# Odd layer's input projection as three fp32r products of high and low parts, the low parts of the weights made alternately by VectorE and GpSimd

### What does this kernel compute?

```python
h = rmsnorm(x, od_mix_norm)
def odd_mixer(h, w_in, conv_c, conv_dn, A_log, dt_bias, dn_norm, w_out):
    c_b, c_c, c_x, dn_qkv, dn_z, dn_beta, dn_alpha = jnp.split(h @ w_in, ODD_SPLITS, axis=-1)  # 512, 512, 512, 1536, 512, 8, 8
    y_c = c_b * conv3_centred(c_c * c_x, conv_c)
    qkv = jax.nn.silu(conv3_centred(dn_qkv, conv_dn))
    q, k, v = (t.reshape(Bb, S, N_HEADS_D, HEAD_DIM_D).transpose(0, 2, 1, 3) for t in jnp.split(qkv, 3, axis=-1))
    q = l2norm(q) * HEAD_DIM_D ** -0.5
    k = l2norm(k)
    ...                                  # gated delta rule, output projection
x = x + odd_mixer(h, ...)
x = x + moe_swiglu(rmsnorm(x, od_ffn_norm), ...)   # 8 experts, top 2
```

### What does the change do?

The normed tokens of the odd layer's mixer are split into a high part `x_h` (ScalarE, all eight tiles) and a low part `x_l` (VectorE, all eight), where before ScalarE and VectorE wrote four f32 tiles each. Each weight chunk is handled in two halves of 128x2048 (t = 0 to 13). ScalarE copies the high part to one of four homes (`odd_hi`), VectorE subtracts it for even t (`odd_lo`), GpSimd for odd t, both in place in the ring; TensorE then forms three fp32r products for each f32 product of before. The 16 columns for beta and alpha are split likewise.

```diff
+        homes_o = [split[:, HALF * i:HALF * i + HALF] for i in (2 * NSTAGE, 1, 2, 3)]
+        def odd_piece(t):
+            s, _, cnt = where["od_in", t // 2]
+            v = slice(s * SLOT + HALF * (t % 2), s * SLOT + HALF * (t % 2) + HALF)
+            return (landed[s], cnt), v
 # GpSimd, before the odd layer's inversions
+                for t in range(1, 14, 2):
+                    _, v = odd_piece(t)
+                    pool.wait_ge(op_hi, t + 1)
+                    pool.tensor_tensor(ringr[:, v], ring[:, v], homes_o[t % NHOME].bitcast(F32), SUB).then_inc(op_lo[1], 1)
 # ScalarE
+                def odd_hi(t):
+                    (sem_, cnt), v = odd_piece(t)
+                    act.wait_ge(sem_, cnt)
+                    if t >= NHOME and t % 2:
+                        act.wait_ge(cv_ps, t - NHOME + 1)
+                    elif t >= NHOME:
+                        act.wait_ge(op_ps, (t - NHOME) // 2 + 1)
+                    elif t:
+                        act.wait_ge(pc_ps, len(pieces) - 4 + t)
+                    act.activation(homes_o[t % NHOME], ring[:, v], ACT.Copy).then_inc(op_hi, 1)
+                odd_hi(0)
+                odd_hi(1)
                 norm(2, "od_mix_norm")
+                odd_hi(2)
+                odd_hi(3)
...
                 def od_copies(m0, m1):
                     for m in range(m0, m1):
+                        if m + 4 < 14:
+                            odd_hi(m + 4)
                         act.wait_ge(cv_ps, m + 1)
 # VectorE
+                odd_lo(0)
                 residual(1)
                 norm(2, "od_mix_norm")
+                odd_lo(2)
...
                 last.then_inc(dve_step, 1)
+                odd_lo(4)
+                odd_lo(6)
                 dve.wait_ge(gc_ps, 1)
...
+                odd_lo(8)
                 dve.wait_ge(cv_sb, 6)
...
+                odd_lo(10)
                 od_conv(0, 4)
+                odd_lo(12)
                 od_conv(4, 6)
                 od_square(0)
                 od_conv(6, 8)
 # norm(2), ScalarE and VectorE
-                if ni == 1:
+                if ni in (1, 2):
                     for k in range(KT):
...
 # TensorE
+                pe.wait_ge(xl_rdy, 16)
                 for a in range(TT):
+                    t = slice(P * a, P * a + P)
                     for k in range(KT):
-                        last = pe.matmul(B[6][:, 16 * a:16 * a + 16], hT[:, k, P * a:P * a + P], ba_w[:, k, :],
-                                         start=(k == 0), stop=(k == KT - 1))
+                        last = three(B[6][:, 16 * a:16 * a + 16], x_h[:, k, t], x_l[:, k, t], bh[:, k, :], bl[:, k, :],
+                                     a == 0 and k == 0, k == KT - 1)
...
                 def od_in(n):
+                    for h in range(2):
+                        wh, wl = halves(n, h)          # waits for op_lo of t = 2n + h
+                        for f in range(4):
+                            m = 2 * n + f // 2
+                            if m >= 4 and h == 0 and f % 2 == 0:
+                                pe.wait_ge(cv_sb, m - 3)
+                            c = slice(P * f, P * f + P)
+                            for k in range(KT // 2):
+                                last = three(B[m % 4][:, SEQ * (f % 2):SEQ * (f % 2) + SEQ], wh[:, k, c], wl[:, k, c],
+                                             x_h[:, 4 * h + k, :], x_l[:, 4 * h + k, :],
+                                             h == 0 and f % 2 == 0 and k == 0, h == 1 and k == KT // 2 - 1)
+                            if h and f % 2:
+                                last.then_inc(cv_ps, 1)
+                        if h == 0:
+                            last.then_inc(op_ps, 1)
...
+                for h in range(2):
+                    wh, wl = halves(6, h)
+                    for a in range(TT):
+                        t = slice(P * a, P * a + P)
+                        for k in range(KT // 2):
+                            last = three(B[4 + a][:, :], x_h[:, 4 * h + k, t], x_l[:, 4 * h + k, t], wh[:, k, :],
+                                         wl[:, k, :], h == 0 and k == 0, h == 1 and k == KT // 2 - 1)
+                        if h:
+                            last.then_inc(z_ps, 1)
```

More of the change, by code:

```diff
@@ L125, in hybrid_trunk @@
         eps_col = sb("eps_col", [P, 2])
-        wsmall = sb("wsmall", [P, KT * 24])
+        with nc.sbuf_tensor("wsmall", [P, KT * 24], F32) as wsmall:
+            pass
+        wsmallr = sb("wsmallr", [P, KT * 24], F32R)
+        ba_hi = sb("ba_hi", [P, KT * 16], F32R)
         ba_w = wsmall[:, 0:KT * 16].rearrange("p (k n) -> p k n", k=KT)
@@ L361, in hybrid_trunk @@
         cv_ps = sem("cv_ps")
+        ba_hi_rdy = sem("ba_hi_rdy")
+        ba_lo_rdy = sem("ba_lo_rdy")
+        op_hi = sem("op_hi")
+        op_lo = [sem("op_lo_dve"), sem("op_lo_pool")]
+        op_ps = sem("op_ps")
         mask_rdy = sem("mask_rdy")
@@ L638, in norm @@
                         if k % 2:
-                            last.then_inc(xh_rdy if k < KT - 1 else hT_act, 1)
+                            last.then_inc(xh_rdy, 1)
                     return
@@ L775, in _ @@
             if UPTO >= 3:
+                def odd_hi(t):
[8 more added lines that the diff above has]
+                    act.activation(homes_o[t % NHOME], ring[:, v], ACT.Copy).then_inc(op_hi, 1)
+                act.wait_ge(wsmall_in, 16)
+                act.activation(ba_hi[:, :], wsmall[:, 0:KT * 16], ACT.Copy).then_inc(ba_hi_rdy, 1)
+                odd_hi(0)
+                odd_hi(1)
                 norm(2, "od_mix_norm")
+                odd_hi(2)
+                odd_hi(3)
                 act.wait_ge(ba_ps, 1)
@@ L924, in norm @@
                     dve.tensor_scalar(xn[:, a, :], x_sb[:, a, :], rstd[:, a:a + 1], None, MUL).then_inc(xn_rdy, 1)
-                if ni == 1:
+                if ni in (1, 2):
                     for k in range(KT):
[L927 to L930, removed]
+                        dve.wait_ge(xh_rdy, 4 * (ni - 1) + k // 2 + 1)
                         dve.scalar_tensor_tensor(x_l[:, k, :], B[k // 2][:, SEQ * (k % 2):SEQ * (k % 2) + SEQ],
                                                  cols[:, COL[name] + k:COL[name] + k + 1], x_h[:, k, :].bitcast(F32),
-                                                 MUL, SUB).then_inc(xl_rdy if k < KT - 1 else hT_dve, 1)
+                                                 MUL, SUB).then_inc(xl_rdy, 1)
                     return
+                done = 1 if ni == 0 else 2
                 for k in range(KT // 2, KT):
@@ L939, in norm @@
                 last.then_inc(hT_dve, 1)
-                dve.wait_ge(hT_dve, ni + 1)
-                dve.wait_ge(hT_act, ni + 1)
+                dve.wait_ge(hT_dve, done)
+                dve.wait_ge(hT_act, done)
             dve.memset(eps_col[:, 0:1], NORM_EPS)
@@ L1223, in _, with odd_lo @@
                                           SUB).then_inc(hf_lo, 1)
+                def odd_lo(t):
+                    _, v = odd_piece(t)
+                    dve.wait_ge(op_hi, t + 1)
+                    dve.tensor_tensor(ringr[:, v], ring[:, v], homes_o[t % NHOME].bitcast(F32), SUB).then_inc(op_lo[0], 1)
+                dve.wait_ge(ba_hi_rdy, 1)
+                dve.tensor_tensor(wsmallr[:, 0:KT * 16], wsmall[:, 0:KT * 16], ba_hi[:, :].bitcast(F32),
+                                  SUB).then_inc(ba_lo_rdy, 1)
+                odd_lo(0)
                 residual(1)
@@ L1490, in norm @@
                             last.then_inc(xnT_ps, 1)
-                if ni == 1:
+                if ni in (1, 2):
                     return
-                pe.wait_ge(hT_act, ni + 1)
-                pe.wait_ge(hT_dve, ni + 1)
+                done = 1 if ni == 0 else 2
+                pe.wait_ge(hT_act, done)
+                pe.wait_ge(hT_dve, done)
             pe.wait_ge(ident_rdy, 1)
@@ L1746, in _, with three @@
             out_projection(0, "ev_out")
+            def three(o, sh, sl, mh, ml, start, stop):
+                pe.matmul(o, sh, mh, start=start, stop=False, skip_group_check=True)
+                pe.matmul(o, sh, ml, start=False, stop=False, skip_group_check=True)
+                return pe.matmul(o, sl, mh, start=False, stop=stop, skip_group_check=True)
             if UPTO >= 2:
@@ L1750, in _ @@
                 pe.wait_ge(x_rdy, 4)
[L1752 to L1756, removed]
                 def ffn_in(n):
@@ L1764, in ffn_in @@
                         if n == 0:
[L1765 to L1768, removed]
+                            pe.wait_ge(xl_rdy, KT // 2 * (h + 1))
                         wh, wl = (v.rearrange("p (k n) -> p k n", k=KT // 2)
@@ L1807, in _ @@
                 norm(2)
-                pe.wait_ge(wsmall_in, 16)
+                pe.wait_ge(ba_lo_rdy, 1)
                 pe.wait_ge(x_rdy, 8)
+                pe.wait_ge(xl_rdy, 16)
+                bh, bl = (v[:, 0:KT * 16].rearrange("p (k n) -> p k n", k=KT) for v in (ba_hi, wsmallr))
```

(11 more changed lines are left out.)

### Where does the old version spend its time?

One profiled execution on the slowest core, in us unless ns is written; L12 is line 12 of the kernel. 1 busy time (PEld: TensorE's weight loads), 2 busy tenths in 40 slices (PEclk: granted clock), 3 DMA queues, 4 the chain that ended last, 5 costly groups with the idle time before them and its releaser, 6 DMA issues.

```text
span 2018.8 us, 24420 instructions
## 1 busy us (share of the span) xinstructions
PE 1858.8 (92%) x9616; PEld 1543.0 (76%) x9616; DVE 1284.8 (64%) x1282; ACT 968.9 (48%) x892; POOL 130.4 (6%) x132
## 2 busy tenths in 40 slices
PE   7992799987999999768799999999999999999998
PEld 3872688883999887666588888888888888888886
DVE  6527322234444317353488888888888888888886
ACT  1141111113434313221377677776777767677674
POOL 1000333320000000331000000000000000000000
PEclk9975698898999999878899999999999999999999
DMA  6330000002355533100399999998999999999993
GB/s 241 94 125 0 1 1 1 1 1 84 130 203 170 186 112 139 43 1 1 126 373 363 326 368 349 343 374 314 378 347 342 371 326 367 347 341 371 323 371 146
DMA packets 199206, 428.90 MB, mean 212 GB/s; under 512 B 10698, under 2 KB 34526, under 8 KB 199134
## 3 DMA queue, kind: packets, MB, share of 16 engines
q1 hardware_dynamic: 199134, 427.90, 58.8%
HBM read 426.82 MB, written 1.05 MB: 212 GB/s over the span
## 4 chain that ended last, share of the span: by engine, by line
PE 90%; DVE 6%; ACT 2%; POOL 1%; issue 1%; DMA 1%; SPq 0%; DVEq 0%; ACTq 0%
PE bank L1945 15%; PE bank L1947 15%; PE bank L1946 15%; PE bank L1822 4%; PE bank L1636 4%; PE bank L1645 3%; PE bank L1754 3%; PE bank L1755 3%; PE bank L1756 3%; PE bank L1648 3%; PE bank L1733 2%; PE bank L1507 2%; PE bank L1518 2%; PE bank L1954 2%; PE bank L1964 1%; PE bank L1988 1%
## 5 line engine op out<-in xcount | busy, mean ns | idle before, releaser
L1454 DVE TENSOR_TENSOR split<-ring,split 128x2048 fp32r<-128x2048 f32 x336 | 764.4, 2289 | 128.5 <-ACT split L895 126.0
L895 ACT ACTIVATE split<-ring 128x2048 fp32r<-128x2048 f32 x336 | 638.5, 1918 | 180.6 <-PE bank L1947 176.0
L1945 PE MATMUL bank<-split 128*128 128x512 f32 x896 | 354.4, 396 | 2.7 <-DVE split L1431 1.4
L1947 PE MATMUL bank<-split 128*128 128x512 f32 x896 | 349.5, 390 | 0.0
L1946 PE MATMUL bank<-split 128*128 128x512 f32 x896 | 348.7, 389 | 0.0
L1945 PEld LDWEIGHTS bank<-split 128*128 128x128 f32 x896 | 168.2, 188 | 36.3 <-issue 1.7
L1947 PEld LDWEIGHTS bank<-split 128*128 128x128 f32 x896 | 168.1, 188 | 35.9
L1946 PEld LDWEIGHTS bank<-split 128*128 128x128 f32 x896 | 168.5, 188 | 33.5
L1945 PE MATMUL bank<-split,ehr_ 128*128 128x512 f32 x448 | 179.9, 402 | 0.0
L1947 PE MATMUL bank<-split,ehr_ 128*128 128x512 f32 x448 | 174.8, 390 | 0.0
L1946 PE MATMUL bank<-split,ehr_ 128*128 128x512 f32 x448 | 174.7, 390 | 0.0
(11 more groups left out here) (414 smaller groups left out, 2583.2 us busy)
## 6 DMA issues: line engine op xcount, KB each, us to landing
ring<-in_od_moe_gate SPq DMA_DIRECT2D x112, 1024.0 KB, 6.9
ring<-in_od_moe_up SPq DMA_DIRECT2D x112, 1024.0 KB, 7.3
ring<-in_od_moe_down SPq DMA_DIRECT2D x112, 1024.0 KB, 6.3
ring<-in_od_w_in SPq DMA_DIRECT2D x7, 2048.0 KB, 7.8
ring<-in_ev_w_in SPq DMA_DIRECT2D x6, 2048.0 KB, 9.3
ring<-in_ev_ffn_gate SPq DMA_DIRECT2D x11, 1024.0 KB, 5.3
ring<-in_ev_ffn_up SPq DMA_DIRECT2D x11, 1024.0 KB, 7.9
ring<-in_ev_ffn_down SPq DMA_DIRECT2D x5, 2048.0 KB, 7.7
```

Source lines behind the costliest of these rows:

```text
L895: act.activation(wst[:, r % NSTAGE, 0, :], ring[:, (r % NHALF) * HALF:(r % NHALF + 1) * HALF], ACT.Copy).then_inc(w_hi, 1)
L1454: dve.tensor_tensor(wst[:, r % NSTAGE, 1, :], ring[:, (r % NHALF) * HALF:(r % NHALF + 1) * HALF], wst[:, r % NSTAGE, 0, :].bitcast(F32), S ...
L1945: pe.matmul(o, hi, wh, start=start, stop=False)
L1947: return pe.matmul(o, lo, wh, start=False, stop=stop)
```

### How fast was the old version?

| | |
|---|---|
| time, median of 3 (lowest to highest) | 2013.79 us (2012.32 to 2017.17) |
| the profiled execution: its time, its span | 2020.54 us, 2018.8 us |
| TensorE busy / VectorE / ScalarE / GpSimd | 92% / 64% / 48% / 6% of the span |
| share of TensorE in the chain that ended last; line 1822 in it | 90%; 4% |
| mean granted TensorE clock | 0.936 |
| a low part by VectorE, 128x2048 (line 1202) | 2291 ns mean of 33 |
| a high part by ScalarE, 128x2048 (line 758) | 1911 ns mean of 33 |
| a GpSimd product of 128x512 f32 (line 591) | 1281 ns mean of 72 |
| granted clock in 700 to 720 us; in each 20 us from 720 to 820 us | 0.73; 1.00 |

### What did the forecast say?

TensorE was taken to bound the kernel from 700 to 810 us. Chunks 0 to 2 about -6.5 us, the rest -4.6, the norm +2 gave -9 us: 2005 us, between 1998 and 2013.

### Did it help?

New time over old: 1.0064, so slower.

The changed kernel takes 2027.2 us (median of 4, 2026.63 to 2029.77) where the kernel before, measured again with it, takes 2013.05 us (median of 4): a ratio of 1.0064, 95% interval 1.0043 to 1.0084. It is slower by about 13 us by this ratio (14 us between the medians); forecast was 2005 us. The profiled execution has a span of 2024.9 us (time 2026.63 us).

The account below looks back on a forecast made before the run.

Parts of the forecast that it names:

- The 16 columns for beta and alpha: TensorE's 16-column products, now 48: forecast left them near their 6.98 us.
- four times 1.28 us, fit in a chunk: GpSimd's subtractions for the odd weight halves: four times 1.28 us, claimed to fit within one chunk.
- the way to the slower side: Half clock after the norm-sums wait, GpSimd slowing VectorE's passes on the same data, 10 us more: about 2020 us; slower 0.08.
- its low parts: VectorE's seven even low parts, 2.3 us each, two of them ahead of the square of q.
- A chunk: TensorE's weight chunk: three products cost 0.365 instead of 0.433 us, so 11.7 us instead of 13.85.
- z: TensorE's z, at the end of the stage: falls from 13.73 to 11 us.
- The longer norm: Before the first product, ScalarE and VectorE pass over all eight token tiles one after the other: about 2 us more.
- The wait from the order in the queues: Low parts ahead of the square, high-part copies ahead of bank copies: square some 5 us after chunk 4, TensorE waits.
- VectorE's last low part ahead of the square: The last of two low parts before the square of q: waits for chunk 4's first half and a copy.
- the norm sums of q: Where TensorE waits for the square, some 5 us after chunk 4; half clock there only in the slower case.

### Why was the prediction wrong?

The prediction was 2005 us, 9 us less than before; the kernel became about 13 us slower. The main cause: GpSimd's subtractions block VectorE. Three of VectorE's instructions in front of the square of q started while a GpSimd subtraction ran and were held until it ended, 12.6 us in all, and TensorE waited 17.6 us at the sums of squares for the norm of q (the norm sums), where the forecast had about 5. With GpSimd's subtractions cut to 64 columns and all else in place, the wait was 5.8 us and the time equal to before (ratio 1.0001, 0.9990 to 1.0012).

**The step that failed: that GpSimd's subtractions, "four times 1.28 us, fit in a chunk", and so cost nothing.** GpSimd was priced by its own time, about 5 us in a chunk of 11.7 us. Its passes do fit (4.6 to 5.5 us each), and TensorE never waits for them from 700 to 820 us. Their price is paid on VectorE: an instruction of it that reads two tensors in SBUF and starts during such a pass is held until the pass ends (5.27, 6.71 and 4.60 us where 1.23, 2.29 and 0.48 are usual). The forecast named GpSimd's passes that slow VectorE's as the way to the slower side, together with half clock at the norm sums, and put 10 us and 2020 us on it; it gave slower only 0.08. It thought of passes on the same data; the product of 128x1024 and the convolution step that were held work on other data than the subtraction beside them. The Trainium skill has the rule on its page "SBUF — State Buffer", section "Who interferes with whom": a VectorE instruction with two SBUF inputs contends with a GpSimd instruction that reads SBUF, the ports that the two share are an exclusive lock, and the order of issue decides which of them blocks, while a VectorE instruction with at most one SBUF input, outside its two-port modes, does not contend. The trace agrees: three residual adds (one input in a bank, one in SBUF) took their usual 0.69 us each during a GpSimd subtraction at 685.76 to 690.68 us, and the two-input ones above were held to its end. It works the other way too: with the small subtractions and the new order in the queues, one of GpSimd's, begun at 775.45 us during a VectorE low part, took 1.75 us instead of 0.33.

**The kernel before already showed it.** Its timeline from 822 to 838 us, where GpSimd starts the delta rule's inversions:

```profile
822.47 1.13 DVE L1306 SCALAR_TENSOR_TENSOR arena<-scr,small,arena 128x128 f32<-128x128 f32 x4
...
823.51 0.68 DVE L1310 TENSOR_TENSOR arena<-arena,scr 128x512 f32<-128x512 f32 x1
823.67 1.64 POOL L582 TENSOR_TENSOR arena<-arena,levmask 128x512 f32<-128x512 f32 x1 [393.20 <-DVE arena L1306]
824.23 1.63 DVE L1311 TENSOR_TENSOR arena<-arena,smask 128x512 f32<-128x512 f32 x1
825.39 1.59 POOL L583 TENSOR_TENSOR arena<-arena,ident 128x512 f32<-128x512 f32 x1
825.90 2.02 DVE L1306 SCALAR_TENSOR_TENSOR arena<-scr,small,arena 128x128 f32<-128x128 f32 x4
```

Two VectorE products of 128x512 stand one after the other: 0.68 us without GpSimd, 1.63 us with it (GpSimd ends at 825.31, VectorE at 825.86). Both lines keep these times in all four of their executions. The group of four (line 1306) takes 1.13 us ahead of them, without GpSimd, and 2.02 us behind them, with it. A line whose duration differs between equal instructions was the sign to follow.

**Not VectorE's own added work.** The forecast also charged VectorE for its low parts. With those cut to 64 columns and GpSimd's whole, the wait stayed at 14.0 us (3.6 us less) and the ratio at 1.0035; with all fourteen low parts on VectorE and none on GpSimd, the wait was 6.8 us and the ratio 0.9994. Giving half of the work to the idle engine (1.0064) cost more than doing all of it on the busy one. "Perfetto Trace Analysis" of the Trainium skill, section "Optimizing Scalar/DVE Operations", warns that moving work between these two might not help; these runs agree.

**What was sized right.** A chunk was to go from 13.85 to 11.7 us: it took 11.6 to 11.7 us at full clock, and chunks 0 to 4 with the small sums 61.7 instead of 72.5 us. z was to take 11 us: 10.9. The longer norm was to cost 2 us: 1.65. The wait from the order in the queues was to be about 5 us: 5.8 with GpSimd's passes small. This match is in part luck. The forecast had VectorE's last low part ahead of the square wait for chunk 4's first half; in that run it waited for the landing of its weights (756.8 us), some 3 us later. And the forecast left out that a chunk in two halves finishes its first column pair three quarters through instead of in the middle: with the order in the queues changed as well, a wait of 2.0 us was left, and the traces put it there.

**Two terms were mis-sized.** The 16 columns for beta and alpha were left near 6.98 us; they took 10.39 us in every changed kernel. Each product costs 0.217 us there, f32 record or fp32r product alike (6.98 us for 32, 10.39 for 48), at a granted clock of 0.50 both before and after: with 16 columns moving the cheaper format saved nothing per record, and 48 take half as long again as 32. And the norm sums of q, 1.72 us for four at full clock, took 3.75 us, because TensorE came out of its wait at half clock (0.50 granted, 1.2 GHz). Together 5.4 us, more than half of the 9 us forecast. With the 12.6 us by which the wait was longer than forecast, they make 18.0 of the 18.4 us between the -9 us of the forecast and the 9.4 us by which the stage became longer.

**A term that the forecast did not have.** The chain's last pieces, before and then after:

```profile
2013.60 0.57 issue
2014.17 0.06 DVE small L1472
```

```profile
2017.42 2.88 issue
2020.30 0.06 DVE small L1523
```

Between the last branch and its last memset VectorE runs nothing for 2.88 us, where it was 0.57. In the four kernels of the experiments, which share the change, it was 2.81 to 2.93 us. The code there is the same. In each of the five the DMA queues for instructions carry two transfers inside this stretch (0.01 and 0.02 MB; in the changed kernel near 2018.3 and 2019.3 us), and in the kernel before none: that VectorE waits there for its own code is likely, but the profile does not say whose code it is, and no run tried it.

The account: the stage is 9.4 us longer in the traces (125.8 against 116.4) and the end 2.3 us, 11.7 us together, inside the measured interval of 9 to 17 us. The parts before and behind the stage, which the change leaves alone, differ by some microseconds between single executions (the kernel before alone spread from 2006 to 2021 us over 26), so a profile is compared stage by stage. Without the block the stage is 3.7 us shorter than before, and the end gives back 2.2: the 1.5 us that remain are within the interval of the times, which fits a time no better than before.

### What carries over to other kernels?

Work for GpSimd is priced on VectorE as well: in these traces a VectorE instruction with two SBUF inputs that starts during a GpSimd one is held to its end, so a long GpSimd instruction beside a VectorE chain costs that chain up to its whole length, whatever the share of time in which GpSimd is idle. Place such passes where VectorE waits or has one input in a bank, or leave them on VectorE, which here needed 2.29 us where GpSimd took 4.6. A stage that gets faster on TensorE also needs its followers sped up: here VectorE had 2 us in hand before the norm sums, and a saving of 10.8 us on TensorE met a chain that had grown, and whose last input now came later within the chunk.

### What did the hardware show that was not expected?

- A subtraction of 128x64 that takes 0.23 us alone took 4.64 us beside a GpSimd pass of 128x2048, and ended 0.1 us after it: it was held to the end of the pass, small as it was.
- After a wait of 2.0 us TensorE was granted 0.54 of its clock over the next 3.7 us (nearly all of them at 1.2 GHz), though the clock was 1.00 during the wait itself; after 17.6 us it was 0.50 over 3.76 us, and 0.94 over the 12.2 us behind them.
- A product of 16 columns costs 0.217 us at half clock in f32 (per record) and in fp32r alike; a 256-wide fp32r product starts every 0.12 us at full clock.
